# A hybrid decoder step with a mixture of experts: down weights issued from a second DMA queue, two experts ahead

## The chip, the cores and the metric

The kernel runs on one core of a Trainium2 chip. The metric is device time in microseconds (us): the median of several runs of the same program. The profile is one execution, recorded by the hardware profiler; its own time stands beside its span in the table below. A difference of 0.2% or less (about 2.1 us) can't be told from no change.

## The reference

One layer of a decoder step for 512 prompt tokens and 8 sample tokens (520 in all), width 1024. A recurrent branch and a windowed attention branch share one input projection, are mixed, and pass a layer norm. Then every token goes through a hierarchical mixture of 32 experts (4 groups of 8), two experts per token. All weights are float32. The part that matters here is the expert:

```python
def expert_block(args):
    xi, e = args
    h = jax.nn.silu(xi @ w_gate[e]) * (xi @ w_up[e])
    return h @ w_down[e]
```

`w_gate` and `w_up` are 1024 x 512 for each expert, `w_down` is 512 x 1024: three arrays of 2 MB per expert, 6 MB for each of 32 experts. The rows of the two chosen experts are weighted, added to the residual and normalised again.

## The kernel before

The program is written engine by engine, with semaphores between them. Until about 510 us it computes the two branches; then the router decides, and a loop over the 32 experts follows (numbered 0 to 31). Each expert takes a block of up to 64 tokens. After the loop the two results of each token are gathered, added and normalised, and written out.

**Slots and chunks.** The expert weights stream through a ring of 11 slots of 2 MB in SBUF (`RING = 11`). They come in chunks of one slot each, listed in `CHUNKS` (lines 128 to 132): expert e has chunk (e, 0) and (e, 1), the first and the second half of its gate and up weights, each made of two DMAs of 1 MB, and chunk (e, 2), its down weights, one DMA of 2 MB. The list runs in the order of use: (e, 0), (e, 1), (e-1, 2), (e+1, 0), and so on. Chunk number n goes into slot n mod 11 and may be loaded once chunk n - 11 has been read; `read_by` (line 427) names the semaphore for that. `landed` (line 422) is what TensorE waits for before it reads a chunk.

**The loads.** All weight DMAs are issued from SyncE's queue (SP), in the order of the list: `load` (line 498) waits until the slot is free and issues the chunk. A loop over n from 11 to 94 (line 550) does this for nearly all chunks; the first 11 are issued one by one before it, while the earlier part of the program still runs, and the last down weights, chunk (31, 2), follow in two halves (line 556). Behind them SP issues the reload of 2 MB of normalised rows (`xr`, line 560).

**TensorE.** For expert e: both halves of gate and up (`gate_up`, lines 1079 to 1094), the transposes of the next expert's tokens (`block_t`, line 1067), the down product of the expert before (`down`, line 1107), and the transposes of this expert's gate and up results (`gate_up_t`). Ahead of expert 31 there are 32 small matmuls that spread the second layer norm's vectors over all partitions (`spread`, line 1123).

**ScalarE (ACT).** For expert e: `copy_gu` copies the gate and up sums out of PSUM, `scale_out` scales the down result of expert e-1, and `sigmoid` acts on the transposed gates. VectorE forms the hidden values from them.

**GpSimd (POOL).** It gathers the tokens of expert e+4 (`gather`, line 713) and scatters the scaled results of each expert (`scatter`, line 722) by indirect DMAs on its own software queue.

So the freeing order in the loop is: the first half of gate and up of expert e frees the slot for chunk (e+2, 2), the second half frees the one for (e+4, 0), and the down product of expert e-1 frees the one for (e+4, 1).

Of the kernel before, what the change touches and what calls it, by code (L numbers as in the profile page):

```python
# [27 lines left out]
P = 128  # L28
# [12 lines left out]
NE = NG * EPG  # L41
# [12 lines left out]
RING = 11  # L54
# [73 lines left out]
CHUNKS = [(0, 0), (0, 1)]  # L128
# [3 lines left out]
PLACE = {c: n for n, c in enumerate(CHUNKS)}  # L132
# [13 lines left out]
def build(nc, A, O):  # L146
    ctx = ExitStack()
    with ctx:
        base = 16512

        def at(name, shape, dt, off):
            return nc.alloc_sbuf_tensor_at(name, shape, dt, offset=base + off)

        def sem(name):
            return ctx.enter_context(nc.semaphore(name))
# [126 lines left out]
        slot = [at(f"slot{n}", [P, 8, 512], F32, SLOT * n) for n in range(RING)]  # L282
# [76 lines left out]
        s_wx = [sem(f"chunk_loaded{n}") for n in range(RING)]  # L359
# [67 lines left out]
        def read_by(n):  # L427

            e, c = CHUNKS[n]
            return (s_guh, s_gup, s_yp)[c], e + 1  # L430
# [7 lines left out]
        def _(sp):  # L438
# [59 lines left out]
            def load(n):  # L498

                if n >= RING:  # L500
                    sp.wait_ge(*read_by(n - RING))
                chunk(CHUNKS[n][1], CHUNKS[n][0], slot[n % RING], s_wx[n % RING])

            def chunk(c, e, dst, signal):

                if c < 2:
                    for n, w in enumerate(("w_gate", "w_up")):
                        src = A[w][bass.ds(e, 1), c * (D // 2):(c + 1) * (D // 2), :].rearrange("e (p j) f -> p (e j f)", p=P)
                        sp.dma_start(dst[:, 4 * n:4 * n + 4, :].rearrange("p j f -> p (j f)"), src).then_inc(signal, 16)  # L509
                else:  # L510
                    src = A["w_down"][bass.ds(e, 1), :, :].rearrange("e (p j) d -> p (e j d)", p=P)
                    sp.dma_start(dst[:, :, :].rearrange("p a b -> p (a b)"), src).then_inc(signal, 16)  # L512
# [35 lines left out]
            load(10)  # L548

            for n in range(RING, 3 * NE - 1):  # L550
                load(n)

            sp.wait_ge(*read_by(3 * NE - 1 - RING))
            w_last = A["w_down"][NE - 1, :, :].rearrange("(p j) d -> p j d", p=P)
# [633 lines left out]
        def _(act):  # L1188
# [199 lines left out]
            def copy_gu(e):  # L1388
                act.wait_ge(s_gup, e + 1)
                if e >= 2:  # L1390
                    act.wait_ge(s_gt, e - 1)
                sc.activation(gu[e % 2][:, :], bank[1 + e % 3], ACT.Copy).then_inc(s_gue, 1)  # L1392

            def scale_out(e):

                act.wait_ge(s_yp, e + 1)
                if e >= 2:
                    act.wait_ge(*stored(e - 2))
                sc.activation(ys[e % 2][:, :], bank[5 + e % 3], ACT.Copy, scale=tabW[:, e:e + 1]).then_inc(s_ye, 1)  # L1399

            def sigmoid(e):
                act.wait_ge(s_gt, e + 1)
                if e >= 2:
                    act.wait_ge(s_hh, e - 1)
                sc.activation(sgm[e % 2][:, :, :], bank[4].rearrange("p (q s) -> p q s", q=4)[:, :, 0:CAP], ACT.Sigmoid).then_inc(s_sgm, 1)  # L1405

            def spread(n0):

                for g in range(2 * n0, 2 * n0 + 4):
                    act.wait_ge(s_mix, g + 1)  # L1410
                    sc.activation(norms[g // 2][:, (g % 2) * 512:(g % 2 + 1) * 512], bank[FREE[g % 4]], ACT.Copy,
                                  scale=1.0 if n0 else ALPHA).then_inc(s_vsp, 1)

            def expert(e):
                if e == NE - 1:
                    act.wait_ge(s_gup, NE - 2)
                    spread(0)
                copy_gu(e)
                if e:
                    scale_out(e - 1)  # L1420
                sigmoid(e)

            act.wait_ge(s_tabc, 3)
            for e in range(NE):
                expert(e)
                if e == 2:
                    act.wait_ge(s_tabo, 1)
                    n_over = act.value_load(ovT[0:1, NOV:NOV + 1], min_val=0, max_val=NOV)
# [674 lines left out]
```

## Time and profile before

| | |
|---|---|
| median of 3 runs | 1044.06 us (1043.23 to 1045.66) |
| the profiled execution's own time | 1046.65 us |
| its span, first to last instruction | 1044.8 us |
| TensorE (PE) matmul busy | 911.2 us, 87% |
| ScalarE busy | 288.7 us, 28% |
| bytes moved by DMA | 264.79 MB, mean 253 GB/s |
| SP's hardware queue | 248.56 MB |
| POOL's software queue | 15.28 MB |

The page cuts the span into 40 slices of 26.1 us and shows for each the busy share of every engine, the granted TensorE clock and the DMA rate. A group of waits names the waiting engine and line, what ended the wait, the total, the number of times and the longest. In a timeline "SPq" is SP's issuing of a DMA; the duration of such a row is the time that the issue took on SP, not the transfer's. "To landing" is from issue to the last byte.

### The profile page before, as it was taken

The numbers are of one execution on the slowest core, as the hardware profiler recorded it, in microseconds if no ns is written. First come the engines' busy times: TensorE is split into PE (matmuls) and PEld (weight loads), VectorE is DVE, ScalarE is ACT, GpSimd is POOL, SyncE is SP. The second block draws the span as 40 slices with busy tenths as digits, with TensorE's granted clock in tenths as the row PEclk, the third lists the DMA queues.
The fourth block names the chain that finished last, engine by engine and source line by source line (L and its number), as shares of the span: only waits on it lengthen the run. The fifth ranks groups of instructions, "written<-read, shape, count | busy, mean of one in ns | idle before, by whom it ended". The sixth has DMA issues, their size and how long they took to land.

```text
span 1044.8 us, 14619 instructions
## 1 busy us (share of the span) xinstructions
PE 911.2 (87%) x5953; PEld 629.8 (60%) x5953; DVE 415.7 (40%) x866; ACT 288.7 (28%) x544; POOL 135.1 (13%) x208
## 2 busy tenths in 40 slices
PE   6999999889999999999559999988777778778973
PEld 6889998888999989998533333333233233233431
DVE  3865867775656444532532111111111111111066
ACT  3666544444353422111401111111011011011124
POOL 2000300000000010030221122111110111110043
PEclk8999999999999999998759999999999999999876
DMA  9324622112212423265599999999999999999942
GB/s 283 109 66 85 189 82 76 48 41 82 82 46 78 88 82 82 81 247 238 220 365 420 420 423 423 421 425 420 423 424 422 422 424 423 421 422 425 408 186 119
DMA packets 86805, 264.79 MB, mean 253 GB/s; under 512 B 29335, under 2 KB 60227, under 8 KB 66098
## 3 DMA queue, kind: packets, MB, share of 16 engines
q1 hardware_dynamic: 79698, 248.56, 61.4%
q0 software_dynamic: 7040, 15.28, 3.9%
q8 instruction: 48, 0.79, 0.3%
q14 instruction: 19, 0.16, 0.1%
HBM read 258.98 MB, written 15.16 MB: 262 GB/s over the span
## 4 chain that ended last, share of the span: by engine, by line
PE 50%; SPq 18%; DMA 14%; DVE 10%; ACT 3%; issue 3%; POOL 1%; POOLq 0%; DVEq 0%; ACTq 0%
PE ps L795 27%; SPq L509 15%; PE ps L1092 10%; DMA slot<-in_w_up 9%; PE ps L1119 5%; SPq L512 2%; DMA raw<-in_w_o 2%; DMA raw<-in_w_in 1%; PE ps L921 1%; DVE rawL L1491 1%; PE ps L887 1%; PE ps L911 1%; PE ps L1076 1%; DVE hL L1572 1%; POOL zT L663 1%
## 5 line engine op out<-in xcount | busy, mean ns | idle before, releaser
L1092 PE MATMUL ps<-slot,xt 128*64 128x512 f32 x512 | 234.6, 606 | 38.6 <-DMA slot<-in_w_up 36.4
L1093 PE MATMUL ps<-slot,xt 128*64 128x512 f32 x512 | 235.1, 607 | 0.0
L1092 PEld LDWEIGHTS ps<-slot,xt 128*64 128x64 f32 x512 | 67.0, 139 | 177.9 <-issue 133.2
L795 PE MATMUL ps<-xTh,wh 128*128 128x260 f32 x704 | 147.3, 291 | 3.4 <-DVE rawL L1491 3.4
L795 PE MATMUL ps<-xTh,rawL 128*128 128x260 f32 x704 | 143.8, 286 | 0.0
L795 PE MATMUL ps<-xTl,wh 128*128 128x260 f32 x704 | 143.5, 286 | 0.0
L1119 PE MATMUL ps<-slot,hT 128*64 128x512 f32 x512 | 116.9, 597 | 27.0 <-issue 25.6
L1971 DVE TENSOR_TENSOR xt<-ps,g 128x512 f32<-128x512 f32 x32 | 22.1, 692 | 250.0 <-PE ps L1076 250.0
L1491 DVE TENSOR_TENSOR rawL<-raw,wh 128x1024 fp32r<-128x1024 f32 x68 | 84.1, 1241 | 80.7 <-ACT wh L1201 80.7
L795 PEld LDWEIGHTS ps<-xTh,wh 128*128 128x128 f32 x704 | 110.5, 192 | 9.4 <-issue 8.5
L795 PEld LDWEIGHTS ps<-xTh,rawL 128*128 128x128 f32 x704 | 110.4, 192 | 0.0
L795 PEld LDWEIGHTS ps<-xTl,wh 128*128 128x128 f32 x704 | 110.3, 192 | 0.0
L1392 ACT ACTIVATE gu<-ps 128x512 f32<-128x512 f32 x32 | 19.1, 597 | 280.0 <-PE ps L1093 280.0
L1201 ACT ACTIVATE wh<-raw 128x1024 fp32r<-128x1024 f32 x68 | 71.3, 1051 | 78.6 <-PE ps L795 43.3
L1119 PEld LDWEIGHTS ps<-slot,hT 128*64 128x64 f32 x512 | 37.9, 137 | 83.7 <-issue 80.8
L709 POOL DMA_INDIRECT ff_half<-ys,idD x32 | 33.3, 1041 | 359.1 <-ACT ys L1399 337.4
L1978 DVE TENSOR_TENSOR sgm<-sgm,ps 128x256 f32<-128x256 f32 x32 | 13.5, 422 | 142.6 <-ACT sgm L1405 142.6
L1093 PEld LDWEIGHTS ps<-slot,xt 128*64 128x64 f32 x512 | 67.1, 139 | 0.0
L1399 ACT ACTIVATE ys<-ps,tabW 128x512 f32<-128x512 f32 x32 | 22.0, 687 | 144.4 <-PE ps L1119 144.4
L663 POOL TENSOR_TENSOR zT<-xTh,xTl 128x520 f32<-128x520 f32 x8 | 13.1, 1662 | 275.9 <-PE ps L921 207.0
L1286 ACT ACTIVATE sS<-sS,nm 128x256 f32<-128x256 f32 (+1 forms) x64 | 30.1, 471 | 46.1 <-DVE es L1611 46.1
L703 POOL DMA_INDIRECT xg<-x_half,idG x32 | 34.7, 1083 | 27.4 <-POOL idG L717 27.4
(326 smaller groups left out, 1257.5 us busy)
## 6 DMA issues: line engine op xcount, KB each, us to landing
slot<-in_w_gate SPq DMA_DIRECT2D x64, 1024.0 KB, 30.2
slot<-in_w_up SPq DMA_DIRECT2D x64, 1024.0 KB, 32.4
slot<-in_w_down SPq DMA_DIRECT2D x31, 2048.0 KB, 33.3
raw<-in_w_in SPq DMA_DIRECT2D x18, 1024.0 KB, 5.1
raw<-in_w_in SPq DMA_DIRECT2D x16, 256.0 KB, 4.5
raw<-in_w_lru_out SPq DMA_DIRECT2D x4, 1024.0 KB, 5.2
raw<-in_w_attn_out SPq DMA_DIRECT2D x16, 256.0 KB, 4.6
raw<-in_w_o SPq DMA_DIRECT2D x4, 1024.0 KB, 5.6
```

The lines of the kernel that those rows point to most:

```text
L509: sp.dma_start(dst[:, 4 * n:4 * n + 4, :].rearrange("p j f -> p (j f)"), src).then_inc(signal, 16)
L663: gp.tensor_tensor(zT[:, i, :], xTh[:, i, :].bitcast(F32), xTl[:, i, :].bitcast(F32), ALU.add).then_inc(s_zx, 1)
L703: pool.indirect_dma_start(out=dst[:, :], out_offset=None, in_=x1_half, in_offset=bass.IndirectOffsetOnAxis(ap=index[:, 0:1], axis=0), boun ...
L709: pool.indirect_dma_start(out=ff_half, out_offset=bass.IndirectOffsetOnAxis(ap=index[:, 0:1], axis=0), in_=src[:, :], in_offset=None, boun ...
L795: last = mm(out_of[:, a, 0:HT], w[:, k, :], x[:, k, a * HT:(a + 1) * HT], start=(k == 0 and n == 0), stop=(k == KT - 1 and n == 2))
L1092: mm(out[0:CAP, :], tokens, w[:, q, :], start=start, stop=stop)
L1093: last = mm(out[CAP:P, :], tokens, w[:, 4 + q, :], start=start, stop=stop)
L1119: last = mm(out[a * CAP:(a + 1) * CAP, :], h[:, q, :], w_down[:, 2 * q + a, :], start=(q == 0), stop=(q == 3))
L1201: sc.activation(whi(t), wcol(t, raw), ACT.Copy).then_inc(s_hi, 1)
L1286: sc.activation(sS[hh][:, j, lo:256], sS[hh][:, j, lo:256], ACT.Exp, bias=nm[:, hh, j:j + 1], accum_out=dn[:, hh, j:j + 1]).then_inc(s_ex, 1)
L1491: v.tensor_tensor(wcol(t, rawL), wcol(t, raw), whi(t).bitcast(F32), ALU.subtract).then_inc(s_lo, 1)
L1971: v.tensor_tensor(x, by_slot(bank[0]), per_slot(g8), ALU.mult).then_inc(s_xte, 1)
```

## The change

The down weights of experts 3 to 30 (28 DMAs of 2 MB) are no longer issued by SP. ScalarE issues them, the one of expert e+2 right after its copy of expert e's gate and up sums. The wait in front of each is the same as before (chunk n - 11 read). SP goes on issuing gate and up chunks in their order. The first 11 chunks, the last down weights, all shapes, slots, semaphores and the arithmetic stay.

```diff
             for n in range(RING, 3 * NE - 1):
-                load(n)
+                if CHUNKS[n][1] < 2:
+                    load(n)
...
+            def load_down(e):
+
+                n = PLACE[(e, 2)]
+                act.wait_ge(*read_by(n - RING))
+                src = A["w_down"][e, :, :].rearrange("(p j) d -> p (j d)", p=P)
+                act.dma_start(slot[n % RING][:, :, :].rearrange("p a b -> p (a b)"), src).then_inc(s_wx[n % RING], 16)
+
             def expert(e):
                 if e == NE - 1:
                     act.wait_ge(s_gup, NE - 2)
                     spread(0)
                 copy_gu(e)
+                if e + 2 < NE - 1 and PLACE[(e + 2, 2)] >= RING:
+                    load_down(e + 2)
                 if e:
                     scale_out(e - 1)
                 sigmoid(e)
```

The end of SP's stream, with the change marked. The rows are the chunks (30, 0), (30, 1), (29, 2), (31, 0), (31, 1) and (30, 2); `slot_182` to `slot_192` are the 11 slots, and the semaphores in brackets tell which product has to have read the slot.

```order
 L509 DMA slot_183<-in_w_gate 128x2048 [waits gate_up]
 L509 DMA slot_183<-in_w_up 128x2048
 L509 DMA slot_184<-in_w_gate 128x2048 [waits block_out]
 L509 DMA slot_184<-in_w_up 128x2048
-L512 DMA slot_185<-in_w_down 128x4096 [waits gate_up_half]
 L509 DMA slot_186<-in_w_gate 128x2048 [waits gate_up]
 L509 DMA slot_186<-in_w_up 128x2048
 L509 DMA slot_187<-in_w_gate 128x2048 [waits block_out]
 L509 DMA slot_187<-in_w_up 128x2048
-L512 DMA slot_188<-in_w_down 128x4096 [waits gate_up_half]
```

Four gate and up DMAs now follow each other where a down DMA stood between them; behind the last row the two halves of chunk (31, 2) follow as before.

ScalarE's work for two experts before, from the middle of the loop (`gu` is the copy, `ys` the scaled down result, `sgm` the sigmoid):

```order
L1392 ACTIVATE gu_195<-ps 128x512 [waits gate_up_T,gate_up]
L1399 ACTIVATE ys_202<-ps,tabW 128x512 [waits scattered1,block_out]
L1405 ACTIVATE sgm_203<-ps 128x256 [waits hidden,gate_up_T]
L1392 ACTIVATE gu_196<-ps 128x512 [waits gate_up_T,gate_up]
L1399 ACTIVATE ys_201<-ps,tabW 128x512 [waits scattered0,block_out]
L1405 ACTIVATE sgm_204<-ps 128x256 [waits hidden,gate_up_T]
```

And now:

```order
L1393 ACTIVATE gu_195<-ps 128x512 [waits gate_up_T,gate_up]
L1420 DMA slot_184<-in_w_down 128x4096 [waits gate_up_half]
L1400 ACTIVATE ys_202<-ps,tabW 128x512 [waits scattered1,block_out]
L1406 ACTIVATE sgm_203<-ps 128x256 [waits hidden,gate_up_T]
L1393 ACTIVATE gu_196<-ps 128x512 [waits gate_up_T,gate_up]
L1420 DMA slot_187<-in_w_down 128x4096 [waits gate_up_half]
L1400 ACTIVATE ys_201<-ps,tabW 128x512 [waits scattered0,block_out]
L1406 ACTIVATE sgm_204<-ps 128x256 [waits hidden,gate_up_T]
```

One DMA issue stands between the copy and the scaling, in 28 of the 32 experts.

## Rows read from the trace of the kernel before

**Rows 1.** The page, second part: DMA share and rate in 40 slices of 26.1 us.

```profile
DMA  9324622112212423265599999999999999999942
GB/s 283 109 66 85 189 82 76 48 41 82 82 46 78 88 82 82 81 247 238 220 365 420 420 423 423 421 425 420 423 424 422 422 424 423 421 422 425 408 186 119
```

**Rows 2.** Stretches: length, busy time (count) PE, PEld, DVE, ACT, POOL; clock, DMA, GB/s.

```profile
580.00:600.00 20.00, 20.00 (x98) 7.42 (x94) 3.61 (x6) 2.84 (x5) 2.89 (x6) 1.00 1.01 420
620.00:640.00 20.00, 20.00 (x96) 7.29 (x94) 4.19 (x8) 2.70 (x5) 4.79 (x8) 1.00 1.03 428
...
760.00:780.00 20.00, 15.71 (x74) 6.18 (x72) 3.07 (x6) 2.72 (x5) 3.71 (x6) 1.00 1.01 423
...
985.00:990.00 5.00, 5.00 (x16) 1.52 (x16) 0.00 (x0) 0.60 (x1) 0.00 (x0) 0.58 0.93 384
990.00:995.00 5.00, 5.00 (x26) 1.62 (x24) 0.00 (x0) 0.60 (x1) 0.00 (x0) 1.00 0.82 333
```

**Rows 3.** Waits from 540 to 1004 us: total, times, longest.

```profile
ACT ys L1399 <- PE ps L1119: 144.4, 32, 5.4
...
PE ps L1092 <- DMA slot<-in_w_up: 36.4, 37, 1.6
```

**Rows 4.** Timeline of SP's queue: start, time the issue took, line, DMA.

```profile
559.25 0.33 SPq L509 DMA_DIRECT2D slot<-in_w_gate  x1
...
571.22 0.33 SPq L509 DMA_DIRECT2D slot<-in_w_gate  x1
...
583.18 0.33 SPq L509 DMA_DIRECT2D slot<-in_w_gate  x1
...
760.56 2.13 SPq L509 DMA_DIRECT2D slot<-in_w_up  x1
...
939.70 3.32 SPq L509 DMA_DIRECT2D slot<-in_w_up  x1
943.06 2.10 SPq L512 DMA_DIRECT2D slot<-in_w_down  x1
...
950.08 9.02 SPq L509 DMA_DIRECT2D slot<-in_w_up  x1
959.14 2.12 SPq L512 DMA_DIRECT2D slot<-in_w_down  x1
```

**Rows 5.** Timeline, all engines, two experts late in the loop.

```profile
767.25 0.64 PE L1092 MATMUL ps<-slot,xt 128*64 128x512 f32 x1 [1.39 <-DMA slot<-in_w_up]
...
776.84 0.69 ACT L1399 ACTIVATE ys<-ps,tabW 128x512 f32<-128x512 f32 x1 [5.29 <-PE ps L1119]
...
782.83 0.64 PE L1092 MATMUL ps<-slot,xt 128*64 128x512 f32 x1 [1.19 <-DMA slot<-in_w_up]
```

**Rows 6.** Timeline, all engines, the last two experts.

```profile
963.47 2.12 SPq L556 DMA_DIRECT2D slot<-in_w_down  x1
...
970.28 0.64 PE L1092 MATMUL ps<-slot,xt 128*64 128x512 f32 x1 [1.19 <-DMA slot<-in_w_up]
...
975.59 3.65 PE L1119 MATMUL ps<-slot,hT 128*64 128x512 f32 x16 [0.97 <-issue]
...
985.17 1.11 PE L1092 MATMUL ps<-slot,xt 128*64 128x512 f32 x1
...
999.72 3.65 PE L1119 MATMUL ps<-slot,hT 128*64 128x512 f32 x16 [1.39 <-DVE hT L1982]
```

**Rows 7.** DMA issues: KB each, us from issue to landing; last row: line 709's landings.

```profile
slot<-in_w_gate SPq DMA_DIRECT2D x64, 1024.0 KB, 30.2
...
slot<-in_w_down SPq DMA_DIRECT2D x31, 2048.0 KB, 33.3
...
slot<-in_w_down SPq DMA_DIRECT2D x2, 1024.0 KB, 32.1
...
xg<-x_half,idG POOLq DMA_INDIRECT x32, 8.3
...
DMA to landing us min/median/max: 2.6/8.0/9.2
```

## The prediction

> **What bounds the kernel now.** I read the slices first. From the 22nd to the 38th, 17 slices or 444 us, the DMA engines are busy throughout and move 408 to 425 GB/s; before and after they do not [rows 1]. So the loop over the experts is a stream of bytes at one rate, and the question is whether TensorE or this stream is late. The stretches answer it: at 580 to 600 us PE is busy all of its 20 us beside a full DMA, at 760 to 780 us only 15.71 [rows 2]. Early in the loop PE sets the pace. It frees slots at 559.25, 571.22 and 583.18, that is every 11.96 us, and SP issues the next gate in 0.33 us [rows 4]. But an expert's three chunks need longer than that to arrive, so the backlog grows, and from about 680 us on PE waits for weights: 37 waits on `in_w_up`, 36.4 us in all [rows 3]. There the second half of gate and up starts at 767.25 and again at 782.83, both times as its weights land: 15.58 us per expert, 5.19 us per chunk [rows 5].
>
> In that state SP's issues take 2.13 us and more, because its queue is full, and weights land 30.2 to 33.3 us after their issue [rows 4, 7]. That long landing is a line of some six chunks (31 us at 5.19 us each), all in the order in which PE will use them.
>
> At the end the roles change once more. The last wait for weights ends at 970.28, with the second half of expert 30 [rows 6]; it was issued at 939.70 [rows 4]. Behind it in SP's line stand five chunks: (29, 2), issued at 943.06, (31, 0), (31, 1), whose second DMA was issued at 950.08, (30, 2) at 959.14 [rows 4], and (31, 2), whose second half was issued at 963.47 [rows 6] and landed 32.1 us later [rows 7], at 995.6. That is 25.3 us for five chunks, 5.06 us each. From 970.28 on PE runs on its own work: expert 31 starts at 985.17, and the last down product at 999.72, with its weights there since 995.6 [rows 6]. The stream is 4.1 us ahead of its last use, and thins out after 985 us [rows 2].
>
> **The change part by part.**
>
> *SP.* It loses 28 waits and 28 issues, with no gain of their own: SP waits because its queue is full. Its line now holds gates and ups alone, and does not run dry: whenever PE waits for expert e, the slots of all chunks up to (e+3, 1) have been freed.
>
> *ScalarE.* It gains 28 waits that are over when it comes to them: `copy_gu(e)` has already waited for both halves of expert e, and the slot needs the first. What it pays is the issue. The price on ScalarE isn't in this trace. The bounds are 0.33 us, an issue into a free queue, and 9.02 us, the longest one shown of SP's full queue [rows 4]; I take 0.33, as at most one or two downs are in this queue. Either is covered: behind the copy ScalarE is idle for 5.29 us until the down product is done [rows 5] (144.4 us in 32 waits [rows 3]), and a sigmoid that came 3.7 us late would still be ahead of its down product, which stands behind the next expert's two halves. Without that cover it would be 28 times 0.33, 9 us. I cost it at nothing.
>
> *POOL's DMAs* get a third line on the same engines. They land after 8.3 and 8.0 us now [rows 7]; gathers run four experts ahead, and a scatter has two experts' time, so twice that costs nothing.
>
> *The transfers themselves.* The bytes are the same, and the engines are full from the same moment on. So the end of the stream, 995.6, does not move, unless the rate does; 20-us stretches show 420 to 428 [rows 2], and 1% of 444 us is 4.4 us. I take no change, and keep 4.4 us on either side for the range.
>
> *The order of landing.* This is where I see the price. Does a down DMA on a second queue stand behind SP's 31 us? POOL's DMAs, on a queue of their own, land in 8.3 us while SP's need 30, and in 2.6 us when the engines are idle at the end [rows 7]: a few us for sharing, not a place behind the line. If ScalarE's queue is treated alike, a down moves at half rate or better: an estimate of 10.4 us (twice 5.19) or less, not 33.3. The Trainium skill ("DMA: Bandwidth & Descriptors", section "Queues, rings and completion order") has each engine take turns between the queues that have work, a packet from each; by that rule it is the same sum, and in line order the sum below would be zero.
>
> So a down that is issued when expert e's gate and up are done lands during expert e+1, and is used behind gate and up of expert e+3, three times 15.58 us later: some 36 us early. It overtakes gates and ups, which come that much later. In the middle of the loop this only shifts the wait, for every byte has to come anyway. At the end it doesn't cancel, because what lands last now is gates and ups with a long chain behind them:
>
> - Behind the second half of expert 30 only three chunks are left, (31, 0), (31, 1) and (31, 2); downs 29 and 30 are in. It lands at 995.6 - 3 x 5.06 = 980.4, 10.1 us later than 970.28.
> - The second half of expert 29 lands two chunks earlier, at 970.3. From there PE's own pace of 11.96 us counts, as everything it needs is there: second half of expert 30 at 982.3. That is later than 980.4, so it decides. (Expert 28's second half has eight chunks behind it with down 30, lands at 955.1, and PE could be at expert 29's by 967.1, before its data.)
> - PE's path from there to the end is as now. 14.9 us to expert 31, at 997.2; its chunks are in at 985.4 and 990.5. Another 14.55 us to the last down product, at 1011.7; in since 995.6. No new wait.
>
> The sum: 982.3 - 970.28 = **12.0 us later**. The profiled execution of 1046.65 (span 1044.8) would be 1058.7. That execution is 2.6 us above the median of the runs; to the median, 1044.06, it makes 1056.1, and I say 1056. With the chunk at 10.1 us alone and the rate 1% either way the sum lies between 6 and 17 us: 1050 to 1061.
>
> **The rivals.**
>
> *Nothing happens.* The order of service stays that of issue: ScalarE's DMA is let in behind what SP has waiting, or the lines share so that a down comes in about its 30 us. For it speaks that SP's stalled issues show something full that both may share; against it POOL's 8.3 us. Time: 1044. The Trainium skill says the like from another side (same page, "Issuing engines are not separate DMA queues"): transfers from all queues interleave on the same 16 engines, and a second issuer saves only its issue time. By that 1044 too; the interleaving agrees with POOL's rows, and no row here bears on what the order of landing costs.
>
> *Faster: two lines keep the engines fuller.* Every per cent gives 4.4 us back at the end of the stream, and so at 970.3, where the sum starts, too. It must first pay the 12.0 us: 2.7%, a mean of 434 GB/s where now 422 are usual, and 3.2% for a gain that shows. Against it: the engines are shown busy all the time, and the best stretch has 428 [rows 2]. At 437 GB/s, 3.6% more, it would give 15.8 us back, and the time would be about 1040.
>
> *The second line is starved.* If a down gets less than a third of the rate, which is its share of the bytes, gates and ups come first and three downs (28, 29, 30) land last, at about 985.5, 990.5 and 995.6. Then down 28 starts at 985.5, down 29 an expert's pace later at 997.5 in place of 975.59 [rows 6]: 21.9 us, 1066. Against it again POOL's rows, where a small line beside SP's gets through at once.
>
> **How the numbers follow.** The forecast has 0.78, "nothing" 0.11, the faster case 0.06, the starved line 0.05. A difference of 0.2%, 2.1 us, can just be told from none. So slower 0.83 (forecast and starved), same 0.11, faster 0.06. The forecast's own range, 1050 to 1061, would leave out the other 0.22; taken down to 1044 it holds "nothing" as well, and 1062 leaves the upper end some room. The starved and the faster case stay outside.
>
> **What would show it.** Right: downs on ScalarE's queue land in about 10 us and gates and ups in more than 31; the DMA rate stays at 420 to 425; PE's waits for weights begin earlier than 680 us; the second half of expert 30 starts near 982 and the last down product near 1012; ScalarE's issues are short and nobody waits for its sigmoid. Wrong: downs that land in 30 us (then no change); a rate above 430 (then the loss shrinks or turns); PE waiting at the down product (then the second line is starved, and it is slower still).

## The result and the profile after

The changed kernel takes 1058.57 us (median of 7 runs, 1054.25 to 1064.44); the kernel before, run beside it, 1044.06 us. The ratio is 1.0125, with a 95% interval of 1.0095 to 1.0154: slower by 1.25%, 13 us (the two medians lie 14.5 us apart). Forecast were 1056, in a range from 1044 to 1062, and slower with a chance of 0.83. The profiled execution takes 1060.15 us with a span of 1058.4 us, 13.6 us more span than before.

The page of the changed kernel, the rate in 40 slices (26.5 us each) and two queues of the third part:

```profile
GB/s 285 102 65 87 184 81 82 41 41 81 81 74 48 88 80 81 102 282 174 263 418 400 421 426 419 423 423 421 425 420 423 422 424 421 422 422 422 285 128 123
...
q1 hardware_dynamic: 75666, 189.84, 47.5%
q10 hardware_dynamic: 4032, 58.72, 13.1%
```

58.72 MB, the 28 downs, have moved from SP's queue (q1) to a second one (q10). The rate in the full part is what it was [rows 1]: 419 to 426. Only one slice stands out, the 22nd, with 400.

The DMA issues of the slots (KB, median us to landing), and the issues on ScalarE's queue by themselves (duration of an issue in ns, then the landings):

```profile
slot<-in_w_gate SPq DMA_DIRECT2D x64, 1024.0 KB, 36.7
slot<-in_w_up SPq DMA_DIRECT2D x64, 1024.0 KB, 39.0
slot<-in_w_down ACTq DMA_DIRECT2D x28, 2048.0 KB, 11.9
```

```profile
L1420 ACTq DMA_DIRECT2D slot<-in_w_down x28: 334/335/383, 559.5 to 958.5; - x28
...
DMA to landing us min/median/max: 10.0/11.9/13.3
```

Downs land in 11.9 us where they took 33.3 [rows 7]; gates and ups need 36.7 and 39.0 where they took 30.2 and 32.4. An issue costs ScalarE 0.335 us, and none is long.

TensorE's waits from 540 to 1018 us (total, times, longest; PEld is its loading of weights), and three of the places where it waited (timeline):

```profile
PEld ps L1093 <- DMA slot<-in_w_up: 66.8, 11, 7.4
PE ps L1093 <- DMA slot<-in_w_up: 57.1, 11, 6.5
```

```profile
658.15 1.11 PE L1093 MATMUL ps<-slot,xt 128*64 128x512 f32 x1 [6.48 <-DMA slot<-in_w_up]
...
940.96 1.12 PE L1093 MATMUL ps<-slot,xt 128*64 128x512 f32 x1 [5.16 <-DMA slot<-in_w_up]
971.35 0.64 PE L1093 MATMUL ps<-slot,xt 128*64 128x512 f32 x1 [4.34 <-DMA slot<-in_w_up]
```

Before there were 37 such waits of at most 1.6 us [rows 3]; now there are 11 of 4.1 to 6.5 us, one at every second expert (9, 11, ... 29), always ahead of its second half. The last is at expert 29. Expert 30 waits for nothing, and the end of the program follows PE's own pace: its last down product starts here, 13.7 us later than before [rows 6]:

```profile
1013.41 3.65 PE L1120 MATMUL ps<-slot,hT 128*64 128x512 f32 x16 [1.39 <-DVE hT L1992]
```

**A measure for the runs.** Runs differ by several us in their first 550 us, and again behind expert 30 (below). So I compare a stretch between them: from ScalarE's copy of expert 0 to its copy of expert 30, called the loop time. First the two rows of the kernel before, then those of the changed one (ScalarE's timelines):

```profile
550.05 0.60 ACT L1392 ACTIVATE gu<-ps 128x512 f32<-128x512 f32 x1 [30.10 <-PE ps L1093]
...
973.99 0.60 ACT L1392 ACTIVATE gu<-ps 128x512 f32<-128x512 f32 x1 [8.80 <-PE ps L1093]
```

```profile
550.26 0.60 ACT L1393 ACTIVATE gu<-ps 128x512 f32<-128x512 f32 x1 [29.71 <-PE ps L1094]
...
976.75 0.60 ACT L1393 ACTIVATE gu<-ps 128x512 f32<-128x512 f32 x1 [12.90 <-PE ps L1094]
988.71 0.60 ACT L1393 ACTIVATE gu<-ps 128x512 f32<-128x512 f32 x1 [6.64 <-PE ps L1094]
```

423.9 us before, 438.5 after: 14.5 us more. The span grew by 13.6, so all of the loss lies in this stretch.

| kernel | downs issued by ScalarE | loop time, us | against before | median, us | ratio (95%) |
|---|---|---|---|---|---|
| before | none | 423.9 | | | |
| changed | 3 to 30, two ahead | 438.5 | +14.5 | 1058.57 | 1.0125 (1.0095 to 1.0154) |
| last three on SP | 3 to 27, two ahead | 424.9 | +1.0 | 1045.45 | 0.9995 (0.9975 to 1.0016) |
| last two on ScalarE | 29, 30, two ahead | 434.2 | +10.3 | 1053.02 | 1.0082 (1.0053 to 1.0112) |
| last one on ScalarE | 30, two ahead | 428.6 | +4.6 | 1049.02 | 1.0044 (1.0032 to 1.0057) |
| one ahead | 3 to 30, one ahead | 437.9 | +14.0 | 1062.59 | 1.0133 (1.0072 to 1.0193) |
| none ahead | 3 to 30, none ahead | 431.5 | +7.6 | 1053.46 | 1.0069 (1.0050 to 1.0087) |
| early ones on SP | 8 to 30, two ahead | 438.3 | +14.3 | 1060.18 (one run) | |
| changed, again | 3 to 30, two ahead | 438.4 | +14.5 | 1054.80 (one run) | |
| filler at expert 29 | 3 to 30, two ahead | 436.9 | +12.9 | 1055.52 (one run) | |

### The profile page after: what moved, and what is told of

It is laid out like the page before. It is cut to its first block, busy times and chain, and to the rows that moved or that the text cites. A ratio compares the mean times of both kernels' runs of the same rounds, so it can differ in the third digit from the quotient of the medians.

```text
span 1058.4 us, 14619 instructions
## 1 busy us (share of the span) xinstructions
PE 932.0 (88%) x5953; PEld 630.9 (60%) x5953; DVE 414.3 (39%) x866; ACT 288.6 (27%) x544; POOL 135.6 (13%) x208
## 3 DMA queue, kind: packets, MB, share of 16 engines
q10 hardware_dynamic: 4032, 58.72, 13.1%
## 4 chain that ended last, share of the span: by engine, by line
PE 50%; DMA 20%; SPq 15%; DVE 9%; ACT 2%; issue 2%; POOL 1%; POOLq 0%; DVEq 0%; ACTq 0%
PE ps L796 29%; DMA slot<-in_w_up 17%; SPq L509 15%; PE ps L1093 9%; PE ps L1120 3%; DMA raw<-in_w_o 2%; PE ps L922 1%; PE ps L888 1%; PE ps L912 1%; DVE rawL L1501 1%; DVE hL L1582 1%; POOL zT L664 1%; PE ps L840 1%; DMA xg<-x_half,idG 1%; PE ps L1184 1%
## 5 line engine op out<-in xcount | busy, mean ns | idle before, releaser
L1093 PE MATMUL ps<-slot,xt 128*64 128x512 f32 x512 | 256.1, 654 | 59.3 <-DMA slot<-in_w_up 57.1
L1094 PE MATMUL ps<-slot,xt 128*64 128x512 f32 x512 | 256.1, 654 | 0.0
L1093 PEld LDWEIGHTS ps<-slot,xt 128*64 128x64 f32 x512 | 73.0, 150 | 215.5 <-issue 142.4
L1094 PEld LDWEIGHTS ps<-slot,xt 128*64 128x64 f32 x512 | 73.0, 150 | 0.0
L1120 PEld LDWEIGHTS ps<-slot,hT 128*64 128x64 f32 x512 | 34.0, 136 | 60.6 <-issue 55.4
## 6 DMA issues: line engine op xcount, KB each, us to landing
slot<-in_w_gate SPq DMA_DIRECT2D x64, 1024.0 KB, 36.7
slot<-in_w_down ACTq DMA_DIRECT2D x28, 2048.0 KB, 11.9
```

The source lines that it names most:

```text
L1093: mm(out[0:CAP, :], tokens, w[:, q, :], start=start, stop=stop)
L1094: last = mm(out[CAP:P, :], tokens, w[:, 4 + q, :], start=start, stop=stop)
L1120: last = mm(out[a * CAP:(a + 1) * CAP, :], h[:, q, :], w_down[:, 2 * q + a, :], start=(q == 0), stop=(q == 3))
```

## The experiments

Two theories stand against each other. **Order:** the stream delivers the same bytes at the same rate, and the loss arises at the end, because downs 29 and 30 have overtaken the last gates and ups. **Loop:** the loss is gathered expert by expert, by long waits that leave a colder TensorE, or by two queues that move less together.

**Only the last three downs back on SP.**

```diff
-                if CHUNKS[n][1] < 2:
+                if CHUNKS[n][1] < 2 or CHUNKS[n][0] >= 28:
                     load(n)
...
-                if e + 2 < NE - 1 and PLACE[(e + 2, 2)] >= RING:
+                if e + 2 < 28 and PLACE[(e + 2, 2)] >= RING:
```

> Only downs 28, 29 and 30 go back to SyncE's queue, at their old places in the line; downs 3 to 27 stay on ScalarE's (25 of 28). Order theory (the loss arises at the end, because downs 29 and 30 have overtaken the last gates and ups): five chunks stand behind the second half of expert 30 again, so it starts near 971 us of the span and the time is 1045 us, between 1044 and 1048. Loop theory (the loss is gathered expert by expert, by a colder TensorE after long waits or by two queues that together move less): 25 of 28 parts of 14.5 us stay, 1057 us.

Measured 1045.45 us, ratio 0.9995: no difference from before. The kernel has 25 of the 28 downs on the second queue and the long waits with them (waits of its trace, 540 to 1000 us):

```profile
PE ps L1093 <- DMA slot<-in_w_up: 47.6, 9, 6.2
```

Nine waits of up to 6.2 us, 47.6 us in all. Before, they were 36.4 us [rows 3], but TensorE also stood 25.6 us ahead of the down products, in 19 short waits whose end the profile puts down to no engine and no DMA ("issue"); in this run one of these is left, 1.1 us:

```profile
PE ps L1119 <- issue: 25.6, 19, 1.7
```

So these waits come to 48.7 us in place of 62.0. The stretch from 640 to 980 us shows where the 13 us went (columns as in [rows 2]), before and then in this run:

```profile
640.00:980.00 340.00, 277.85 (x1270) 105.27 (x1266) 50.36 (x90) 37.76 (x69) 50.94 (x83) 1.00 1.01 422
```

```profile
640.00:980.00 340.00, 291.05 (x1265) 103.05 (x1262) 50.35 (x90) 37.83 (x69) 50.76 (x82) 0.92 1.01 422
```

At a granted clock of 0.92 TensorE is busy 13.2 us longer, at the same rate of the stream. The long waits do leave a lower clock, but what that costs here comes out of time in which TensorE waited before. The loop theory falls here. The 1.0 us that is left in the loop is about what the thin start below costs.

**Only the last two, and only the last one, on ScalarE.** The reverse, from the changed kernel:

```diff
-                if CHUNKS[n][1] < 2:
+                if CHUNKS[n] not in ((29, 2), (30, 2)):
...
-                if e + 2 < NE - 1 and PLACE[(e + 2, 2)] >= RING:
+                if e + 2 in (29, 30):
```

> The reverse: only downs 29 and 30 are issued by ScalarE, two experts ahead; the other 26 stay on SyncE's queue. Order theory: the whole loss is there, since only three chunks stand behind the second half of expert 30: it starts between 980 and 985 us, time 1054 to 1058 us. Loop theory: 2 of 28 parts of 14.5 us, 1045 us.

For a single down the two conditions are `CHUNKS[n] != (30, 2)` and `e + 2 == 30`.

> Only down 30 is issued by ScalarE, two experts ahead; the other 27 stay on SyncE's queue. Order theory: one chunk less than before the change stands behind the second half of expert 30, four in place of five, so against the start of the loop it starts 5.1 us later than before the change and the time is 5 us longer, 1049 us; with two such downs it was 8.6 us. Loop theory: one part of 28, no difference that shows, 1044.6 us.

One down costs 4.6 us of loop time, two cost 10.3: near the 5.06 us per chunk that the forecast took from the last landings [rows 6, 7]. With two, the second half of expert 30 waits for its landing again:

```profile
548.52 0.60 ACT L1393 ACTIVATE gu<-ps 128x512 f32<-128x512 f32 x1 [29.67 <-PE ps L1094]
```

```profile
979.02 0.64 PE L1093 MATMUL ps<-slot,xt 128*64 128x512 f32 x1 [1.22 <-DMA slot<-in_w_up]
```

Its loop began 1.5 us earlier than before (548.52 against 550.05), so that is 980.55 on the clock of the forecast, which has this landing at 980.4. In time it is 0.82%, 8.6 us, and 0.44%, 4.6 us; the first lies 1 us below the expected range, the second where it was expected. The order of landing is shown as the main cause: two of 28 downs make most of the loss, and 25 others next to none.

**Issued later.** One ahead and none ahead differ from the changed kernel in the index alone (none ahead is shown, one ahead has `e + 1`):

```diff
-                if e + 2 < NE - 1 and PLACE[(e + 2, 2)] >= RING:
-                    load_down(e + 2)
+                if e < NE - 1 and PLACE[(e, 2)] >= RING:
+                    load_down(e)
```

> ScalarE issues the down weights of expert e+1 after its copy of expert e, one expert ahead in place of two. Order theory: down 30 is issued behind the second half of expert 29, whose landing then has six chunks behind it (965 us); down 30 still overtakes the second half of expert 30, which lands near 980.4 us and starts as it lands, 10 us later than before the change: 1054 us. Loop theory: 28 issues on the second queue as in the change, 1058 us.

> ScalarE issues the down weights of expert e after its copy of expert e, with one expert's gate and up products to cover some 12 us of transfer. Order theory: down 30 is issued only when the second half of expert 30 is done, so four chunks stand behind that half: it starts near 975.4 us, 5 us later than before the change, 1049 us, plus what TensorE may wait for a down product itself (it needs the weights 12 us after their issue at the earliest, they take 10 to 13). Loop theory: 28 issues on the second queue as in the change, 1058 us.

None ahead was expected at +5 and has +7.6 in the loop; one ahead was expected at +10 and has +14.0. In time none ahead takes 1053.46 us, halfway between the 1049 of the order theory and the 1058 of the loop theory. One ahead takes 1062.59 us (four runs, 1052.69 to 1063.05), above both 1054 and 1058; some 4 us of that stand ahead of the loop, which begins at 554.35 in its profile, 4.1 us later than in the changed kernel and before ScalarE issues any weights. So by their size these two don't tell the theories apart. The places of the waits say more: with one ahead the last wait is at the second half of expert 30, as the order theory has it, where the changed kernel waits at expert 29.

```profile
987.20 1.12 PE L1093 MATMUL ps<-slot,xt 128*64 128x512 f32 x1 [3.32 <-DMA slot<-in_w_up]
```

In the loop both came some 3 or 4 us late, and the stretch from 550 to 580 us says in part why. Its row in four kernels (columns as in [rows 2]): before, changed, one ahead, none ahead.

```profile
550.00:580.00 30.00, 29.24 (x140) 11.15 (x142) 6.68 (x12) 5.56 (x9) 6.19 (x10) 1.00 1.01 422
```

```profile
550.00:580.00 30.00, 29.24 (x140) 11.23 (x140) 6.67 (x12) 5.56 (x9) 5.99 (x10) 1.00 0.98 405
```

```profile
550.00:580.00 30.00, 29.24 (x138) 10.79 (x135) 5.84 (x10) 4.72 (x8) 4.13 (x7) 1.00 0.96 378
```

```profile
550.00:580.00 30.00, 29.24 (x140) 11.23 (x140) 6.68 (x12) 5.56 (x9) 5.91 (x10) 1.00 0.94 365
```

At the start of the loop there is no backlog yet: SP issues in 0.33 us [rows 4], and a slot that is filled later leaves the engines idle. Against 422 GB/s the three lose 1.2, 3.1 and 4.1 us of transfer in these 30 us. The first issue by SP before, and by ScalarE in the changed kernel, of the same down:

```profile
555.82 0.33 SPq L512 DMA_DIRECT2D slot<-in_w_down  x1
```

```profile
559.48 0.38 ACTq L1420 DMA_DIRECT2D slot<-in_w_down  x1
```

The last landings bear it out. Count the chunks that stand behind the last half that TensorE waits for, as the forecast did, and put the times on the clock of the kernel before (by the copy of expert 0). Then this half lands 0.8 us later than counted in the changed kernel (expert 29, five chunks, 970.3), 2.5 with one ahead (expert 30, three, 980.4) and 4.0 with none ahead (expert 29, seven, 960.2). The low clock behind that wait is the rest: from the start of the half to its copy it is 5.07 us with one ahead and 5.40 with none ahead, in place of 3.71. For one ahead 10.1 + 2.5 + 1.4 makes the 14.0. None ahead did not wait at expert 30, as was expected, but at expert 29, and from there TensorE's pace decided.

**The thin start by itself.**

```diff
-                if CHUNKS[n][1] < 2:
+                if CHUNKS[n][1] < 2 or CHUNKS[n][0] < 8:
...
-                if e + 2 < NE - 1 and PLACE[(e + 2, 2)] >= RING:
+                if e + 2 < NE - 1 and e + 2 >= 8:
```

> Downs 3 to 7 go back to SyncE's queue, 8 to 30 stay on ScalarE's. Theory of the thin start (in the change the stream moves 405 GB/s in place of 422 between 550 and 580 us because ScalarE issues the first downs some 4 us later while nothing else is waiting; 1.2 us of transfer are lost for good): the rate of that stretch is 420 to 424 again and the last weights land at the same distance from the start of the loop as before the change, 1.0 us earlier than in the change. If the thin start has another cause, the rate stays near 405. The time itself stays within the spread of the change, 1054 to 1060 us.

The rate of the stretch is 422 again:

```profile
550.00:580.00 30.00, 29.24 (x140) 11.19 (x140) 6.68 (x12) 5.56 (x9) 6.10 (x10) 1.00 1.01 422
```

and the second half of expert 29 starts 1.3 us earlier than in the changed kernel, 969.90 with a loop that began at 550.13, against 971.35 and 550.26. The last weights land some 1.5 us earlier, where 1.0 was expected (second half issued at 967.7 in place of 968.3, the two halves landing after 27.6 and 28.6 us in place of 28.5 and 29.6). The other runs agree: 405 to 407 GB/s in the three others in which ScalarE issues the early downs two ahead, 421 and 423 in the two in which SP does. So the cause of the thin start is shown. The time did not gain: TensorE then took 1.1 us longer for that half (6.53 us to the copy, against 5.40), at a low clock.

**The clock behind a long wait.** From the changed kernel, ten pairs of filler matmuls in TensorE's gap at expert 29; their results are not used:

```diff
             def gate_up(e):
...
                 for half, signal in enumerate((s_guh, s_gup)):
+                    if half and e == NE - 3:
+                        for q in range(5):
+                            for r in range(2):
+                                mm(bank[0][r * CAP:(r + 1) * CAP, :], xt[e % 2][:, 0:CAP], slot[place(e, 0)][:, q, :],
+                                   start=True, stop=True)
                     pe.wait_ge(*landed(e, half))
```

> The changed kernel with 20 extra matmuls (10 pairs, 4.3 us at full clock, into a PSUM bank that is free there) between the two halves of expert 29, where TensorE waits 4.34 us. Clock theory (1.7 of the loss come from the lower clock that the last long wait leaves behind it): the granted clock stays at 1.00 behind the wait, the second half of expert 29 takes 3.5 us in place of 5.3, and the rest follows 1.7 us earlier. Rival: the clock falls all the same, because the work in the gap is of the same kind as before it and the fall has another cause; then nothing changes. If the wait is not at expert 29 in this run, the filler costs up to 4.3 us.

The stretches around the wait (columns as in [rows 2]), first of the changed kernel, then with the filler:

```profile
966.00:971.00 5.00, 1.01 (x6) 0.12 (x2) 0.00 (x0) 0.00 (x0) 0.00 (x0) 1.00 0.97 405
972.00:975.00 3.00, 3.00 (x10) 0.80 (x8) 0.00 (x0) 0.00 (x0) 0.00 (x0) 0.52 1.01 421
976.00:980.00 4.00, 4.00 (x22) 1.54 (x20) 1.38 (x2) 0.60 (x1) 0.00 (x0) 1.00 1.00 416
```

```profile
966.00:970.00 4.00, 3.81 (x18) 1.00 (x14) 0.00 (x0) 0.00 (x0) 0.00 (x0) 1.00 0.97 404
970.00:975.00 5.00, 4.97 (x24) 1.96 (x26) 0.59 (x1) 0.60 (x1) 0.00 (x0) 1.00 1.02 419
```

Without filler TensorE is idle for 4.34 us, works on, and runs at 0.52 from 972 to 975, nearly all of it at the lower of its two levels, 1.2 in place of 2.4 GHz. With the gap filled the clock stays up. From the start of the half to the copy it then takes 3.70 us (970.03 to 973.73) in place of 5.40: the expected 1.7 us. The loop time falls by 1.6 us. This is one execution, but two of the changed kernel agree within 0.1 us of loop time.

**The changed kernel again.**

> The changed kernel once more, for a second profile. Expected: the same wait for weights at the second half of every second expert, 4 to 6.5 us each, with the lower TensorE clock behind it. If the runs of 1054 us are those in which the last such wait falls on expert 30 and not 29, a profile of that kind shows the second half of expert 30 starting as it lands, 10 us later than before the change, and one of 1058 us shows the wait at expert 29 again.

The wait is at expert 29 here too, and the loop time the same, 438.4; so the guess about the runs of 1054 us is wrong for this one. This execution differs in its start (1.96 us earlier at expert 0) and behind expert 30, where the 32 small matmuls and what follows them kept their clock. The 32 matmuls, first of the profile after, then of this one:

```profile
993.80 5.13 PE L1130 MATMUL ps<-vec,ident 32*128 32x128 f32 x32 [0.20 <-ACT ys L1400]
```

```profile
991.81 3.80 PE L1130 MATMUL ps<-vec,ident 32*128 32x128 f32 x32 [0.20 <-ACT ys L1400]
```

And the three microseconds from 999 us, in the same order (columns as in [rows 2]):

```profile
999.00:1002.00 3.00, 3.00 (x8) 0.87 (x10) 0.00 (x0) 0.57 (x1) 0.00 (x0) 0.50 0.15 57
```

```profile
999.00:1002.00 3.00, 3.00 (x16) 1.00 (x14) 0.00 (x0) 0.00 (x0) 0.00 (x0) 1.00 0.02 8
```

From the copy of expert 30 to that of expert 31 it is 19.26 us in the one (988.71 to 1007.97) and 15.96 in the other (986.71 to 1002.67): 3.3 us with the same instructions and the same wait of 0.20 us, at a granted clock of 0.50 against 1.00. In the profile before it was 20.28 (973.99 to 994.27), the slow kind.

## Why the prediction was right, point by point

*What bounds the kernel* held: the stream bounds the middle, and PE's own path the end.

*SP and ScalarE* at nothing: right. An issue takes 0.335 us, the end taken of 0.33 to 9.02, and TensorE waits for ScalarE once in the loop, 0.2 us ahead of the 32 small matmuls, as it did before.

*POOL's DMAs* at nothing: right. They land after 7.1 and 7.0 us, where they took 8.3 and 8.0.

*The order of landing*: right, and shown from both sides. An estimate of 10.4 us or less for a down's transfer was a little short, 11.9 measured, and the gates and ups became some 6 us slower (30.2 to 36.7, 32.4 to 39.0). The Trainium skill ("DMA: Bandwidth & Descriptors", "Queues, rings and completion order") has each DMA engine take turns between the queues that have work. The trace agrees with it: a down of 2 MB lands in 11.9 us beside gates and ups that need 36.7 and 39.0. The same page of the Trainium skill ("Issuing engines are not separate DMA queues") says that a second issuer saves only issue time, which stood beside the rival "nothing happens" in the forecast. Here the rate does stay the same, 422 GB/s, but the time does not, since the order of landing counts too.

*The sum*: 12.0 us forecast, 14.5 in the loop. The path was the one forecast: the second half of expert 29 starts as it lands, and PE's pace of 11.96 us decides from there (976.75 to 988.71). Two parts were missing. The half of expert 29 started 0.8 us later than forecast, 421.1 us behind expert 0's copy in place of 420.25. That is the step "the engines are full from the same moment on", which failed: they run thin at 550 to 580 us, 405 GB/s, 1.2 us of transfer, and the end of the stream moved with it, from 995.6 to 996.8 at the earliest (issued at 968.3, 28.5 us or more to land). And the half took 5.40 in place of 3.71 us, 1.7 us of low clock; the forecast had no term for the clock. 12.0 + 0.8 + 1.7 = 14.5. The filler shows the second part and the early ones on SP the first, each in one execution. In the span 1.0 us of it comes back: before the change TensorE waited 0.97 us ahead of down 29 [rows 6], one of the 19 short waits, and now it doesn't. That these are waits for the down's weights is argued: 18 and 19 of them are left where all but two or one of the downs stay on SP's queue, none in the changed kernel, and down 29 would land at 975.3 by 5.06 us per chunk; the profile names no releaser.

*The signs*: the rate, the short issues, the landings and the waits that begin earlier (658 in place of 680 us) came as listed. The last down product starts at 1013.4, forecast near 1012; the second half of expert 30 at about 985 (988.71 less 3.71), forecast near 982.

*The faster rival* needed 434 GB/s; 422 were measured. *The starved line* would have shown TensorE waiting at a down product; no such wait appears.

## What to carry to other kernels

Here the transfers filled the engines, and moving some to a second queue gave no rate (422 GB/s both times), only another order: what overtook delayed what it overtook, by about its bytes over the rate. In such a stream, ask what still stands behind the last transfer that a long chain of work waits for, and keep the order of use there; in the middle, 25 downs out of order cost nothing that the times show. Look at the start of such a stream too: before the backlog existed, later issue lost 1.2 to 4.1 us of transfer.

## What was not expected

- The waits gathered in pairs of experts. Before, from expert 12 on, each expert waits a little; with downs on the second queue one expert runs at PE's pace of 11.96 us and the next waits 4 to 6.5 us, for eleven pairs in a row with about 31.3 us each (658.15 to 971.35 in ten steps). Why it settles into twos was not tried.
- A gap of 4.3 us in TensorE's work at expert 29 cost 1.7 us more behind it by the lower clock, and filling it kept the clock up. Behind the waits in the middle the clock falls too (0.92 with the last three on SP), but there it did not lengthen the loop.
- The same kernel has a 3.3 us slower or faster end with the clock behind 32 small matmuls, 5.13 or 3.80 us for them. That, and about 2 us before the loop, make the distance between the executions of 1060.15 and 1054.80 us. The one of 1064.44 us was not profiled.
